# A mixture-of-experts stage in another order: each down projection directly behind its own gate and up

**Trace summary.** The page is one execution under the profiler, slowest core; times in us unless marked ns, Lnnn a source line. Parts: engine busy times, 40 slices in busy tenths (PEclk is TensorE's granted clock), DMA queues, the critical chain, the costliest instruction groups (busy, mean ns, idle before and its releaser), DMA issues.

```text
span 692.3 us, 9120 instructions
## 1 busy us (share of the span) xinstructions
PE 548.5 (79%) x3223; PEld 357.0 (52%) x3223; DVE 319.6 (46%) x778; ACT 183.1 (26%) x341; POOL 189.1 (27%) x219
## 2 busy tenths in 40 slices
PE   1738999999999977699994595887979998787800
PEld 1327864477665733377783463554545564454400
DVE  2195445468999679963667020211212221111227
ACT  4151234321334656543322110110101111111132
POOL 1061533032533014900000541222223332322205
PEclk9869999999999989899995598999999999999965
DMA  8991200347563069440119299999999999999362
GB/s 360 377 325 33 95 29 0 121 148 278 177 249 122 1 260 421 171 132 2 62 40 382 63 322 378 392 395 387 380 393 410 387 369 380 396 399 403 126 250 121
DMA packets 40706, 168.48 MB, mean 243 GB/s; under 512 B 11796, under 2 KB 11828, under 8 KB 25312
## 3 DMA queue, kind: packets, MB, share of 16 engines
q1 hardware_dynamic: 35120, 159.56, 61.4%
q0 software_dynamic: 5408, 8.48, 3.8%
q10 hardware_dynamic: 144, 0.00, 0.0%
HBM read 163.73 MB, written 12.67 MB: 255 GB/s over the span
## 4 chain that ended last, share of the span: by engine, by line
PE 44%; DMA 26%; DVE 20%; issue 4%; ACT 3%; POOL 1%; SPq 1%; POOLq 0%; DVEq 0%; ACTq 0%
DMA region_w<-in_w_up_dram 20%; PE ps L1095 10%; PE ps L1114 5%; PE ps L1029 4%; PE ps L866 4%; DMA region_w<-in_w_ada_dram 4%; PE ps L860 3%; DVE region_m L1534 3%; PE ps L856 3%; DVE small L1531 3%; PE ps L839 3%; PE ps L902 2%; PE ps L1084 2%; DVE region_t L1590 2%; POOL split_w L430 1%
## 5 line engine op out<-in xcount | busy, mean ns | idle before, releaser
L1095 PE MATMUL ps<-region_w,region_y 128*64 128x256 f32 x960 | 123.1, 414 | 39.2 <-DMA region_w<-in_w_up_dram 37.6
L1095 PEld LDWEIGHTS ps<-region_w,region_y 128*64 128x64 f32 x960 | 81.3, 149 | 91.1 <-issue 64.1
L433 POOL TENSOR_TENSOR split_w<-region_w,split_w 128x512 fp32r<-128x512 f32 x40 | 53.2, 1362 | 108.2 <-ACT split_w L420 108.2
L1788 DVE COPY region_qk<-ps 128x128 f32<-128x128 f32 x32 | 9.3, 292 | 148.6 <-PE ps L1103 148.6
L725 POOL DMA_INDIRECT y_dram<-region_y,small x32 | 32.4, 1013 | 161.9 <-DVE region_y L1794 161.9
L1369 ACT ACTIVATE region_y<-ps 64x256 f32<-64x256 f32 x32 | 12.1, 378 | 195.5 <-PE ps L1095 195.5
L1114 PE MATMUL ps<-region_w,region_qk 128*64 128x512 f32 x240 | 58.1, 605 | 1.1 <-issue 1.1
L1794 DVE COPY region_y<-ps 128x512 f32<-128x512 f32 x32 | 22.1, 692 | 64.2 <-PE ps L1114 64.2
L866 PE MATMUL ps<-split_w 128*128 128x512 f32 x128 | 36.8, 416 | 5.5 <-POOL split_w L430 5.5
L856 PE MATMUL ps<-split_w 128*128 128x512 f32 x128 | 35.2, 419 | 5.7 <-ACT split_w L1206 5.7
L713 POOL DMA_INDIRECT region_t<-h_dram,small x32 | 31.6, 988 | 28.2 <-POOL small L710 28.2
(11 more groups left out here) (246 smaller groups left out, 904.1 us busy)
## 6 DMA issues: line engine op xcount, KB each, us to landing
region_w<-in_w_gate_dram SPq DMA_DIRECT2D x30, 1024.0 KB, 14.1
region_w<-in_w_up_dram SPq DMA_DIRECT2D x30, 1024.0 KB, 18.6
region_w<-in_w_down_dram SPq DMA_DIRECT2D x30, 1024.0 KB, 20.9
region_w<-in_w_ada_dram SPq DMA_DIRECT2D x16, 1024.0 KB, 4.8
region_w<-in_w_in_dram SPq DMA_DIRECT2D x6, 2048.0 KB, 8.9
region_w<-in_w_ada_dram SPq DMA_DIRECT2D x4, 2048.0 KB, 18.5
region_h<-in_w_out_dram SPq DMA_DIRECT2D x1, 4096.0 KB, 14.7
region_h<-y_dram SPq DMA_DIRECT2D x8, 512.0 KB, 6.8
```

The costliest lines, as they stand in the source:

```text
L433: eng.tensor_tensor(lo[:, row, :], raw(w)[:, row, :], hi[:, row, :], ALU.subtract).then_inc(pchain, 1)
L1095: last = pe.matmul(ps[2 + j % 2][CAP * m:CAP * m + CAP, 0:FE], xgT[:, j % 2, k, :], (w_g, w_u)[m][:, k * FE:(k + 1) * FE], start=(k == 0), ...
```

**Starting point.**

| what | value |
|---|---|
| median of 3 runs | 693.91 us (693.1 to 701.27) |
| the profiled execution's own time / its span | 694.08 us / 692.3 us |
| busy: PE, DVE, ACT, POOL | 548.5, 319.6, 183.1, 189.1 us |
| chain that ended last | PE 44%, DMA 26%, DVE 20% |
| largest piece of the chain: DMA of the up weights | 20% |
| DMA read from HBM and written | 163.73 MB, 12.67 MB |
| gathers and scatters of rows | 8.41 MB in all |
| expert weights, gate / up / down, issue to landing | 14.1, 18.6, 20.9 us (median) |
| silu, L1369 / hidden product, L1782 / hidden copy, L1788 | 0.38 / 0.42 / 0.29 us each |
| transposes of gathered rows (8 of them), L1084 | 0.9 to 1.0 us |
| gated product of the last part, L1840, alone / beside GpSimd's addition | 1.28 / 2.75 us |
| addition of x2: GpSimd, L776 / VectorE, L1845 | 3.32 / 1.22 us |

**Reference program.**

```python
x = x + gate1 * rms_norm(mix, g_post_mix[l])
h2 = rms_norm(x, g_pre_ffn[l]) * (1 + scale2) + shift2
y = hierarchical_moe(h2, ...)         # per expert:
    # gate = h2 @ w_gate[e]   (1024 -> 256)
    # up   = h2 @ w_up[e]     (1024 -> 256)
    # out += (silu(gate) * up * comb[:, e]) @ w_down[e]   (256 -> 1024)
x = x + gate2 * rms_norm(y, g_post_ffn[l])
```

**Patch.** TensorE's step of expert e becomes: gate and up of e, transpose of the gathered rows of e+1, transpose of the hidden rows of e, down of e. VectorE and ScalarE follow the same order. SyncE reloads a ring place in two parts: gate and up once gate/up of its expert is done, down once its down is done. Gate and up of the last expert are loaded in two halves each, and TensorE starts on the first halves. The first spare place is loaded right behind ring place 3, the second after the first gather. The stores of h2 to DRAM are issued by GpSimd in place of SyncE. In the last part VectorE adds x2 to all four tiles.

The diff, without the declarations of semaphores:

```diff
@@ -456,10 +456,18 @@
         LOGIT_BANK = (6, 6, 6, 0)
         PAIRS = [(t, hp) for t in range(NT) for hp in range(H // 2)]
 
-        def load_expert(eng, e, places, done, down_done=None):
-            for m, (w, k) in enumerate(((w_gate, KD), (w_up, KD), (w_down, FC))):
+        def load_gate_up(eng, e, places, done):
+            for m, w in enumerate((w_gate, w_up)):
                 src = w[bass.ds(e, 1)].rearrange("e p k n -> p (e k) n")
-                eng.dma_start(places[m].rearrange("p (k n) -> p k n", k=k), src).then_inc(down_done if down_done and m == 2 else done, 16)
+                eng.dma_start(places[m].rearrange("p (k n) -> p k n", k=KD), src).then_inc(done, 16)
+
+        def load_down(eng, e, places, done):
+            src = w_down[bass.ds(e, 1)].rearrange("e p k n -> p (e k) n")
+            eng.dma_start(places[2].rearrange("p (k n) -> p k n", k=FC), src).then_inc(done, 16)
+
+        def load_expert(eng, e, places, done):
+            load_gate_up(eng, e, places, done)
+            load_down(eng, e, places, done)
 
 
         SPARE = 4 * RING
@@ -469,7 +477,8 @@
             return [expert_w[:, j, m, :] for m in range(3)]
 
         def load_ring(eng, e, j):
-            load_expert(eng, e, ring_w(j), expert_loaded[j], slot_loaded[j])
+            load_gate_up(eng, e, ring_w(j), expert_loaded[j])
+            load_down(eng, e, ring_w(j), slot_loaded[j])
 
         def weights_of(i, n, late=False):
 
@@ -598,34 +607,38 @@
             sp.dma_start(w_router[:, :, NG:NL], a["w_router_expert"][0].rearrange("(k p) n -> p k n", p=P)).then_inc(router_loaded, 16)
             sp.dma_start(b_router[:, 0:NG], a["b_router_group"][0].partition_broadcast(P)).then_inc(router_loaded, 16)
             sp.dma_start(b_router[:, NG:NL], a["b_router_expert"][0].partition_broadcast(P)).then_inc(router_loaded, 16)
-            for t in range(NT):
-                if t == NT - 1:
-                    sp.wait_ge(mix_done, 2 * NT)
-                    load_ring(sp, 2, 2)
-                sp.wait_ge(h2_ready, 2 * t + 2)
-                sp.dma_start(h2_dram[t * P:(t + 1) * P, :], h2[:, t, :]).then_inc(h2_stored, 16)
+            sp.wait_ge(mix_done, 2 * NT)
+            load_ring(sp, 2, 2)
             load_ring(sp, 3, 3)
-
-
+            load_expert(sp, SPARE, spare_w[0], spare_loaded)
             sp.wait_ge(logit_mm, NT)
-            sp.wait_ge(gathered[RING - 1], 16)
-            for m in range(2):
-                load_expert(sp, SPARE + m, spare_w[m], spare_loaded)
+            sp.wait_ge(gathered[0], 16)
+            load_expert(sp, SPARE + 1, spare_w[1], spare_loaded)
+
+            def reload(used, e, j):
+
+                sp.wait_ge(gu_done, used + 1)
+                load_gate_up(sp, e, ring_w(j), expert_loaded[j])
+                sp.wait_ge(down_done, used + 1)
+                load_down(sp, e, ring_w(j), slot_loaded[j])
 
             with sp.Fori(0, SPARE // RING - 1) as i:
                 for j in range(RING):
-                    sp.wait_ge(down_done, i * RING + (j + 1))
-                    load_ring(sp, i * RING + (j + RING), j)
+                    reload(i * RING + j, i * RING + (j + RING), j)
             for j in range(RING):
-                sp.wait_ge(down_done, SPARE - RING + j + 1)
-                load_ring(sp, SPARE + 2 + j, j)
+                reload(SPARE - RING + j, SPARE + 2 + j, j)
             with sp.Fori(SPARE // RING, NE // RING - 2) as i:
                 for j in range(RING):
-                    sp.wait_ge(down_done, i * RING + (j + 3))
-                    load_ring(sp, i * RING + (j + RING + 2), j)
-            for j in range(2):
-                sp.wait_ge(down_done, NE - 2 - RING + j + 1)
-                load_ring(sp, NE - 2 + j, j)
+                    reload(i * RING + (j + 2), i * RING + (j + RING + 2), j)
+            reload(NE - 2 - RING, NE - 2, 0)
+
+            sp.wait_ge(gu_done, NE - RING)
+            for half_of, done in ((0, first_half_loaded), (1, expert_loaded[1])):
+                rows = slice(half_of * KD // 2, (half_of + 1) * KD // 2)
+                for m, w in enumerate((w_gate, w_up)):
+                    sp.dma_start(ring_w(1)[m].rearrange("p (k n) -> p k n", k=KD)[:, rows, :], w[NE - 1][:, rows, :]).then_inc(done, 16)
+            sp.wait_ge(down_done, NE - RING)
+            load_down(sp, NE - 1, ring_w(1), slot_loaded[1])
 
             def more(r, e, m):
 
@@ -644,10 +657,7 @@
                     src = y_dram[2 * (k * S + t * P):2 * (k * S + t * P + P), :].rearrange("(p two) n -> p (two n)", two=2)
                     sp.dma_start(y_back[:, k, t, :], src).then_inc(tile_loaded[t], 16)
             for t in range(NT):
-                if t < NT - 1:
-                    sp.wait_ge(fin_out, t + 1)
-                else:
-                    sp.wait_ge(fin_gated, NT)
+                sp.wait_ge(fin_out, t + 1)
                 sp.dma_start(out_rows[t], y_back[:, 0, t, :]).then_inc(stored, 16)
             sp.wait_ge(stored, 16 * NT)
 
@@ -702,6 +712,9 @@
                       allow_small_or_imprecise_dtypes=True).then_inc(setup, 1)
             pool.iota(iota_slot, pattern=[[0, 2], [1, CAP]], base=0, channel_multiplier=0,
                       allow_small_or_imprecise_dtypes=True).then_inc(setup, 1)
+            for t in range(NT):
+                pool.wait_ge(h2_ready, 2 * t + 2)
+                pool.dma_start(h2_dram[t * P:(t + 1) * P, :], h2[:, t, :]).then_inc(h2_stored, 16)
             pool.wait_ge(h2_stored, 16 * NT)
             pool.wait_ge(gath_idx, 1)
 
@@ -771,9 +784,6 @@
             pool.sem_inc(more_turn, 1)
             more_rounds(pool, more)
             pool.engine_nop().then_inc(all_scattered, 1)
-            for t in range(NT - 1):
-                pool.wait_ge(fin_gated, t + 1)
-                pool.tensor_tensor(y_back[:, 0, t, :], y_back[:, 0, t, :], x2[:, t, :], ALU.add).then_inc(fin_out, 1)
 
         @block.tensor
         def _(pe):
@@ -1084,13 +1094,18 @@
                     last = pe.transpose(ps[j % 2][:, k * CAP:(k + 1) * CAP], x_gath[:, j, k:D:KD], ident[0:CAP, 0:CAP])
                 last.then_inc(xgT_done, 1)
 
-            def gate_up(e, j, weights):
+            def gate_up(e, j, weights, by_halves=False):
                 (w_g, w_u, _), loaded, count = weights[:3]
-                pe.wait_ge(loaded, count)
+                if by_halves:
+                    pe.wait_ge(first_half_loaded, 32)
+                else:
+                    pe.wait_ge(loaded, count)
                 pe.wait_ge(xgT_out, e + 1)
                 if not (isinstance(e, int) and e < 2):
                     pe.wait_ge(hid_ready, e - 1)
                 for k in range(KD):
+                    if by_halves and k == KD // 2:
+                        pe.wait_ge(loaded, count)
                     for m in range(2):
                         last = pe.matmul(ps[2 + j % 2][CAP * m:CAP * m + CAP, 0:FE], xgT[:, j % 2, k, :],
                                          (w_g, w_u)[m][:, k * FE:(k + 1) * FE], start=(k == 0), stop=(k == KD - 1))
@@ -1116,37 +1131,29 @@
                                          start=(k == 0), stop=(k == FC - 1))
                 last.then_inc(down_done, 1)
 
-            def turn_of(i, n):
-
-                return i + n // RING
-
-            def step(i, n, late=False):
+            def expert(i, n, late=False, last=False):
 
                 e, j = i * RING + n, n % RING
-                gate_up(e, j, weights_of(i, n, late))
-                hidden_T(i * RING + (n - 1), (n - 1) % RING)
-                rows_T(i * RING + (n + 1), (n + 1) % RING, turn_of(i, n + 1))
-                down(i * RING + (n - 1), (n - 1) % RING, weights_of(i, n - 1, late))
+                weights = weights_of(i, n, late)
+                gate_up(e, j, weights, by_halves=last)
+                if not last:
+                    rows_T(i * RING + (n + 1), (n + 1) % RING, i + (n + 1) // RING)
+                hidden_T(e, j)
+                down(e, j, weights)
 
             rows_T(0, 0, 0)
-            gate_up(0, 0, weights_of(0, 0))
-            rows_T(1, 1, 0)
-            step(0, 1)
-            step(0, 2)
-            with pe.Fori(0, SPARE // RING - 1) as i:
-                for n in range(3, 3 + RING):
-                    step(i, n)
-            for n in range(3, 3 + RING):
-                step(SPARE // RING - 1, n)
-            with pe.Fori(SPARE // RING, NE // RING - 1) as i:
-                for n in range(3, 3 + RING):
-                    step(i, n, late=True)
-            last_turn = NE // RING - 1
-            gate_up(NE - 1, RING - 1, weights_of(last_turn, RING - 1))
-            hidden_T(NE - 2, RING - 2)
-            down(NE - 2, RING - 2, weights_of(last_turn, RING - 2))
-            hidden_T(NE - 1, RING - 1)
-            down(NE - 1, RING - 1, weights_of(last_turn, RING - 1))
+            for n in range(RING):
+                expert(0, n)
+            with pe.Fori(1, SPARE // RING) as i:
```

(56 more changed lines are left out.)

**Estimate beforehand.** Transfers of expert weights were taken to bound the kernel from about 400 to 642 us. Minus 8 us (idle DMA filled), minus 3.7 us (tail) and zero for the rest gave minus 12 us: 682 us, range 676 to 688.

**After the run.** The edit saved 1.5% of the run time.

The changed kernel takes 683.67 us (median of 4 runs, 679.69 to 686.12) against 694.47 us before: a ratio of 0.985, 95% interval 0.981 to 0.989, so 7.5 to 13.5 us less. The profiled execution took 685.17 us, with a span of 683.4 us.

What follows compares the result with a forecast made beforehand.

Steps and rivals of the forecast that it cites:

- minus 8 us: Start of the expert stage, 380 to 395 us: the early spare-place load fills 11 us of idle DMA, but for some 3.
- The 3 us around the first gather: Part of the idle DMA stretch from 380 to 395 us that the early spare-place load would leave unfilled: some 3 us.
- Freeing places earlier brings little either, since the queue is full already: Expert stage, reloads of ring places: asking for weights sooner gains little, as the DMA queue is already full.
- the tail, minus 3.7 us: End of the expert stage: from last up weights to last down product 5.7 us in place of 9.4.
- VectorE's additions at zero: Last part: VectorE alone pays 1.28 plus 1.22 us against 2.75 us beside GpSimd, so no gain.
- the step of 7.4 us: TensorE's time per expert: 0.8 us more in the new order, still under DMA's 8.7, no cost on the path.
- The rival, a lower clock: Gaps within each expert lower TensorE's clock: 12 us an expert against 8.7, ten give about 710 us; chance of slower 0.05.

**Why the prediction was right in its sum and wrong in three of its terms.**

The forecast was 682 us, 12 us less; measured were 683.67 us and 10.8 us less between the medians. In the profiles the two stretches that the change touches gave 12.0 us: the expert stage (from the issue of the load of ring place 2 to the end of the last down product) 10.1 us, the rest behind it 1.9 us. That the sum held so closely is luck in part: terms that were too large and terms put at nothing made up for each other.

**The main cause: an expert's weights are loaded early, into idle DMA engines.** The forecast said that loading the first spare place right behind ring place 3 fills a hole of about 11 us but for 3, minus 8 us. The engines were 0.12 busy from 20 to 32 us behind the issue of place 2 before, and 0.77 after: 7.8 us of transfers more. Put alone into the kernel before (with the stores of h2 moved to GpSimd and ring place 3 earlier), this load shortened the expert stage from 295.7 to 289.0 us (the kernel to 0.990 of its time). With the spare places alone loaded late in the changed kernel, the stage grew from 285.5 to 292.6 us. So it is worth 6.6 to 7.1 us, some two thirds of the stage's gain. The 3 us around the first gather held too: the window 390 to 395 us is 0.47 busy.

**Wrong: "Freeing places earlier brings little either, since the queue is full already".** That was read from the kernel before, whose late start hides it. With the early load alone the queue ran dry in two places, 0.61 busy for 10 us and 0.88 busy for 15 us: (1 - 0.61) x 10 + (1 - 0.88) x 15 = 5.7 us idle. In the old order a place came free only behind the gate/up of the next expert, and the two experts in the spare places free no ring place at all, so that no load was issued for about 19 us. Asking for gate and up as soon as gate/up is done, still in the old order, took the stage from 289.0 to 284.9 us: minus 4.1 us, where the forecast had about nothing. In the changed kernel the two holes are closed as well (0.92 and 1.02 busy), yet its last up weights land only 0.8 us earlier than with the early load alone.

**Wrong in size: the tail, minus 3.7 us.** The forecast let the last down product end 5.7 us behind the landing of the last up weights, against 9.4 us before, and counted half a gate/up (1.8 us) behind that landing, thanks to the loads in halves. Measured are 6.7 us (643.4 to 650.13 us), so the term is minus 2.7 us. TensorE was still at expert 30 when the first halves landed at 640.3 us, and started on them at 642.66 us, so that 2.9 us of gate/up were left behind the landing. With the last expert loaded whole the tail was 7.5 us: the halves gave 0.8 us. The shorter tail did not make the stage shorter than the old order can: with the same early loads and the reload part by part, the old order had its tail of 9.4 us, but its last up weights landed 3.4 us earlier (275.4 against 278.8 us behind the issue of place 2), and its stage was 0.7 us shorter. Why they land later in the new order is open.

**Wrong: VectorE's additions at zero.** The forecast set 1.28 + 1.22 us a tile against 2.75 us for the gated product beside GpSimd's addition and called it even. The rest of the kernel fell from 35.2 to 33.3 us, and with GpSimd's additions put back it was 35.5 us. Two things were left out. Before, the last tile paid for both, a gated product of 2.97 us beside GpSimd and its own addition on VectorE of 1.22 us; from the first gated product to the last addition it is 15.0 us before and 14.2 us after. And the program ended with GpSimd: its closing instruction was through 0.9 us behind SyncE's before, 1.2 us with the additions put back, and some 21 us ahead of it in the changed kernel.

Each of GpSimd's additions takes 2.34 to 3.32 us, and the gated product beside it takes 2.75 to 2.97 us in place of 1.28. The Trainium skill says of this, in "GPSIMD Engine Reference", section Specifications, that GpSimd's SBUF interfaces are shared with VectorE, with contention where VectorE's instruction has two SBUF inputs. The trace agrees: the gated product has two such inputs. The sum of a token's two rows, just ahead of it, has two as well and keeps its 1.28 us; there it is GpSimd's addition that takes longer (3.32 us beside both, 2.34 us beside the product alone).

**Right in size: the step of 7.4 us.** It measures 7.30 us against 6.59 us before. It stays under what an expert costs the DMA engines (3.41 MB at 395 GB/s are 8.6 us, an estimate), and from 521 to 602 us, where the experts follow each other every 7.3 us without a wait for weights, the engines are 1.02 busy. That it costs nothing at all is not shown: the later landing of the last weights in the new order may be its price. **The rival, a lower clock, did not come:** over the first 270 us of the stage the granted clock was 0.94 of full speed after and 0.90 before. (Its own figures, ten experts at 12 us in place of 8.7, give about 715 us and not 710.)

In sum, the forecast's minus 8, about 0, minus 3.7 and 0 stand against minus 6.6 (early load), minus 0.8 (last weights landing earlier still), minus 2.7 (tail) and minus 1.9 us measured. In the old order, asking earlier was worth minus 4.1 us, with no change of the tail.

**What to carry to other kernels.**

In a stage bound by transfers, look for the idle DMA engines at its start, and fill them with any load whose place is free: here nearly all of what was moved there came off the stage (7.8 us of transfers, 6.6 to 7.1 us). Then look again at how early places are asked for, since the early start drains the queue sooner and uncovers waits that the page before does not show. A full queue in one kernel is no proof that earlier requests are worth nothing in the next.

Read changes of 1 to 3 us from a stretch of the profile between two fixed events, not from whole times: here the part ahead, whose computation was untouched, varied by 5 us between profiles, and the stage of kernels that should be alike by 1.3 us.

Where one engine is freed of work near the end of a program, look also at what each engine does last: here GpSimd's closing instruction, and no product or store, ended the program before.

**What the runs showed of the hardware.**

The stores of h2, moved to GpSimd's queue, landed after 2.9 us in the median (2.7 us from SyncE before), but the last of the four took 9.5 us against 3.0, and the first gather 6.32 us against 3.49: they run beside 9 MB of weight loads. With the spare places loaded late, the same store took 9.4 us beside the 6 MB of ring places 2 and 3, and the gather 3.6 us. The Trainium skill says in "DMA: Bandwidth & Descriptors", section "Issuing engines are not separate DMA queues", that transfers of all issuing engines run on the same 16 engines and interleave, and these numbers agree with it. The second spare place waits for this gather: its load is issued at 393.18 us, right behind the landing at 393.12, and from 391 to 394 us the engines are 0.02 to 0.28 busy. So the slower gather may be what leaves most of the 3 us idle; no run tells it apart.
